# Where the turned operands of a chunked two-way scan stand among its level products

### Which function is being tuned?

```
def step(S, inp):
    r_t, w_t, k_t, v_t, a_t, b_t = inp
    Sa = jnp.einsum('bhij,bhj->bhi', S, a_t)
    S = S * w_t[:, :, None, :] + Sa[..., None] * b_t[:, :, None, :] + v_t[..., None] * k_t[:, :, None, :]
    y = jnp.einsum('bhij,bhj->bhi', S, r_t)
    return S, y
```

### What does the change do?

- The turned operands are taken in the order `bt`, `vb`, `kt`. The two groups of `bt` stand on PE between the pair products and level 1. One group stands at the end of each of the levels 1 to 4, behind both second products: `vb` of direction 0, `vb` of direction 1, `kt` of direction 0, `kt` of direction 1. They are written to bank 1 in place of bank 3. ACT copies them out at the same places of its order.
- The second products go to the upper half of bank 0, whose lower half has the first products.
- DVE makes a direction's first inverse block before it masks its pairs, and one drain is gone.
- At levels 2 to 4 `rates` runs for both directions behind the updates and transposes of both.
- SP waits for another count before it loads the next `vb`, after the new order of the groups.

```diff
-        TOKENS = {2: ((0, 0), (1, 0)), 3: ((0, 1), (1, 1)), 4: ((0, 2), (1, 2))}
+        TOKENS = {0: ((0, 0), (1, 0)), 1: ((0, 1),), 2: ((1, 1),), 3: ((0, 2),), 4: ((1, 2),)}
...
-                            sp.wait_ge(tok_psum[d], NTOK * (g - 1) + 1)
+                            sp.wait_ge(tok_psum[d], NTOK * (g - 1) + 2)
...
+                def tokens(g, l):
+                    for dt, q in TOKENS.get(l, ()):
+                        if q == 0:
+                            pe.wait_ge(masks_ready[dt], 2 * g + 1)
+                        else:
+                            pe.wait_ge(tok_read[dt], NTOK * g + q)
+                        if q == 1:
+                            pe.wait_ge(vb_in[dt], 16 * g + 16)
+                        x = (bt, vb, kt)[q][dt]
+                        for i in range(NI):
+                            ins = turned(at_bank(dt, 1, i), x[:, i])
+                        ins.then_inc(tok_psum[dt], 1)
...
+                    tokens(g, 0)
                     for l in range(1, NL + 1):
...
-                        for dt, q in TOKENS.get(l, ()):
-                            if q == 0:
-                                pe.wait_ge(masks_ready[dt], 2 * g + 2)
-                                pe.wait_ge(vb_in[dt], 16 * g + 16)
-                            else:
-                                pe.wait_ge(tok_read[dt], NTOK * g + q)
-                            x = (vb, bt, kt)[q][dt]
-                            for i in range(NI):
-                                ins = turned(at_bank(dt, 3, i), x[:, i])
-                            ins.then_inc(tok_psum[dt], 1)
                         for d in range(2):
                             pe.wait_ge(prod_ready[d], NPR * g + l)
                             for i in range(NI):
-                                x = prod(d, l)[:, i]
-                                ins = heads(packed(at_bank(d, 1, i, C // 2), l), x, half_of(invT[d][:, i], l, d == 0))
+                                ins = heads(packed(at_bank(d, 0, NI + i, C // 2), l), prod(d, l)[:, i],
+                                            half_of(invT[d][:, i], l, d == 0))
                             ins.then_inc(xax_psum[d], 1)
+                        tokens(g, l)
...
-                        mask_pairs(d, bm, 0)
                         v.tensor_tensor(inv[d], pair_banks(d, 0).rearrange("p (a w b) -> p a w b", w=2, b=C)[:, :, 0],
                                         lvl[:, d, 0:1, :].broadcast_to([P, NI, C]), ALU.mult)
-                        v.drain()
+                        mask_pairs(d, bm, 0)
...
-                            v.tensor_tensor(x, x, packed(bank(4 * d + 1, W // 2), l), ALU.add)
+                            v.tensor_tensor(x, x, packed(ps[:, 4 * d * 512 + W // 2:4 * d * 512 + W], l), ALU.add)
...
-                            if more and 2 <= l <= 4:
+                        if more and 2 <= l <= 4:
+                            for d in range(2):
                                 rates(g + 1, d, l - 2)
```

More of the change, by code:

```diff
@@ L965, in decays, with keep_tokens @@
                     act.activation(cum, cum, ACT.Exp, scale=(DECAY if d == 0 else -DECAY)).then_inc(exp_ready[d], 1)
+                def keep_tokens(g, l):
+                    for dt, q in TOKENS.get(l, ()):
+                        act.wait_ge(tok_psum[dt], NTOK * g + q + 1)
+                        act.copy(flat((tokb, tokv, tokk)[q][dt]), bank(4 * dt + 1)).then_inc(tok_read[dt], 1)
                 def step(g):
+                    keep_tokens(g, 0)
                     for l in range(1, NL + 1):
@@ L972, in step @@
                                      packed(bank(4 * d, W // 2), l)).then_inc(prod_ready[d], 1)
[L973 to L976, removed]
+                        keep_tokens(g, l)
                     for c in range(2):
```

### What does the profiler show before the change?

The page is one execution under the profiler, slowest core; times in us unless marked ns, Lnnn a source line. Parts: engine busy times, 40 slices in busy tenths (PEclk is TensorE's granted clock), DMA queues, the critical chain, the costliest instruction groups (busy, mean ns, idle before and its releaser), DMA issues. The chain is left out here.

```text
span 2927.0 us, 83909 instructions
## 1 busy us (share of the span) xinstructions
PE 2645.4 (90%) x36096; PEld 2097.0 (72%) x36096; DVE 1965.9 (67%) x3190; ACT 1397.1 (48%) x2105; POOL 301.6 (10%) x251
## 2 busy tenths in 40 slices
PE   5999988995999998996964999999999999999994
PEld 3455544664888888894534888888888888888882
DVE  3244157786556565545138888988888888888882
ACT  3111145773222122222133666766667676677663
POOL 0000000002111131112200100000000100010100
PEclk8999998997889889897987999999999999999997
DMA  3113124003111222106326999999999999999984
GB/s 125 38 43 134 43 116 196 1 1 80 53 46 46 70 58 54 46 4 232 122 86 220 320 320 346 325 321 327 328 323 330 323 320 322 346 323 321 327 283 160
DMA packets 283471, 547.41 MB, mean 187 GB/s; under 512 B 13376, under 2 KB 97088, under 8 KB 283168
## 3 DMA queue, kind: packets, MB, share of 16 engines
q1 hardware_dynamic: 274320, 508.63, 49.4%
q0 software_dynamic: 8848, 34.08, 4.4%
HBM read 490.24 MB, written 52.43 MB: 185 GB/s over the span
## 5 line engine op out<-in xcount | busy, mean ns | idle before, releaser
L1726 DVE SCALAR_TENSOR_TENSOR arena<-arena 128x1024 f16<-128x1024 f32 x768 | 898.2, 1219 | 44.3 <-ACT arena L1671 43.0
L1623 PE MATMUL ps<-arena 128*128 128x160 f16 x12288 | 854.2, 233 | 5.4 <-DVE arena L1735 3.1
L1623 PEld LDWEIGHTS ps<-arena 128*128 128x128 f16 x12288 | 850.8, 98 | 8.9 <-DVE arena L1735 3.2
L1671 ACT ACTIVATE arena<-arena 128x1024 f16<-128x1024 f32 x768 | 760.1, 1049 | 90.8 <-PE ps L1651 90.4
L878 PE MATMUL ps<-arena 64*64 64x32 f32 (+2 forms) x11520 | 475.7, 236 | 70.7 <-DVE arena L1065 30.5
L878 PEld LDWEIGHTS ps<-arena 64*64 64x64 f32 x11520 | 449.1, 147 | 81.9 <-DVE arena L1065 38.6
L1641 PE MATMUL ps<-arena 128*128 128x512 f16 x1536 | 342.6, 379 | 0.0
L387 PE MATMUL ps<-arena 128*128 128x512 f16 (+1 forms) x1584 | 285.7, 344 | 0.7 <-ACT arena L236 0.7
L1641 PEld LDWEIGHTS ps<-arena 128*128 128x128 f16 x1536 | 145.0, 98 | 177.0 <-DVE arena L1726 6.3
L387 PEld LDWEIGHTS ps<-arena 128*128 128x128 f16 x1584 | 154.9, 98 | 131.7 <-ACT arena L236 1.2
L1692 ACT ACTIVATE arena<-ps 128x160 f32<-128x160 f32 x256 | 77.7, 304 | 252.8 <-PE ps L1623 252.7
(11 more groups left out here) (227 smaller groups left out, 2777.2 us busy)
## 6 DMA issues: line engine op xcount, KB each, us to landing
arena<-w_gate SPq DMA_DIRECT2D x128, 1024.0 KB, 6.5
arena<-w_up SPq DMA_DIRECT2D x128, 1024.0 KB, 6.7
arena<-w_down SPq DMA_DIRECT2D x128, 1024.0 KB, 6.9
arena<-feat SPq DMA_DIRECT2D x120, 256.0 KB, 4.6
feat<-arena SPq DMA_DIRECT2D x20, 640.0 KB, 3.0
arena<-w_in SPq DMA_DIRECT2D x21, 512.0 KB, 3.8
arena<-tokens SPq DMA_DIRECT2D x20, 512.0 KB, 4.0
feat<-arena POOLq DMA_DIRECT2D x1, 7680.0 KB, 22.8
```

Source lines behind the costliest of these rows:

```text
L1623: ins = pe.matmul(ps[:, o:o + SLOTS], part(4 * c + 2 * w + k // 4, pw) [:, k % 4, f * P:(f + 1) * P], xT2[:, px, k], start=(k == 0 and i = ...
L1671: act.activation(split[k % SPLIT][:, q * PW:(q + 1) * PW], ring[k % RING][:, q * PW:(q + 1) * PW], ACT.Copy, scale=W_SCALE).then_inc(w_hi, 1)
L1726: v.scalar_tensor_tensor(split[k % SPLIT][:, WCH + q * PW:WCH + (q + 1) * PW], ring[k % RING][:, q * PW:(q + 1) * PW], W_SCALE, split[k % ...
```

### What were the times without the change?

| | us |
|---|---|
| median of three runs | 2928.87 (2924.75 to 2931.72) |
| the profiled execution | 2928.77 |
| its span (first to last instruction) | 2927.0 |
| the scan within the span | 712 to 1318 |

### What was expected?

The scan was taken as bound by PE, its order in the levels and half-rate clock: ten steps of about 49.7 us make 497.5 for 600.8, 103 less, so 2826, with hand-overs 2828; range 2814 to 2845, extended to 2865.

### What happened to the run time?

Change in run time: -2.7%.

The changed kernel takes 2845.11 us (median of four, 2841.82 to 2858.42) beside 2926.81 for the kernel before: a ratio of 0.9729, 95% interval 0.9694 to 0.9765. The profiled execution took 2841.82 us, its span is 2839.6, 87.4 less than before.

A forecast was written before the change was run, and what follows sets the result against it.

The forecast's parts named there:

- Opening ... nothing lost, 0.1 gained: Start of a step: `bt` groups fill PE's idle time, first update at T+10.2 in place of T+10.34.
- 1.03 + 4 x 1.02 = 5.1 us: PE's time for one level, a turned group and four product groups without waits, in place of 6.92 us.
- no break from the pairs to the first chunk: PE without idle time through opening and levels, so full clock; some 5.1 us a step gained from the clock.
- a cold start of the first step: The scan starts cold, so the first step was given 1 us more.
- The wait for POOL between levels 1 and 2: PE waits for POOL's level 2 mask of direction 1, ready T+13.4, wanted T+13.2: 0.2 us once a step.
- The first chunk, 6.35: From level 5's update to the first chunk's outputs: 6.35 us at full clock, in place of 7.86 in step 3.
- hand-overs: Allowance of 0.2 to 0.3 us a step between PE's groups that no row shows yet, moving 2826 to 2828.
- the turned operands wouldn't keep the clock up: Rival: slow stretches stay, only the order pays, about 2876 us, or 2850 with half of them gone; 14 in 100.
- dense levels might run at half rate: Rival: level products with one turned group don't hold full clock, 20 us a step slower, some 3025 us; 5 in 100.
- A new wait in the levels: Rival: ACT's turned-group copy or the group's own wait holds PE, 0.6 us a level, 24 us, 2852; 6 in 100.
- Not on the path: Rival: the update-to-second-product chain sets the level, so moving PE's filler changes nothing, 2929 us; 2 in 100.
- bank 0 shared by both products costs nothing: First and second products in one bank: taken at nothing, at most 0.37 us a level, 18 us in all.

The follow-up runs named there:

- mask first: The changed kernel, but DVE masks a direction's pairs before its first inverse block, as in the kernel before: 2813.71 us, ratio 0.9616.
- mask first and POOL by level: The changed kernel with the pairs masked before the first inverse block and POOL masking level 2 of both directions ahead of later levels: 2808.13 us, ratio 0.9596.
- POOL by level: The changed kernel, but POOL masks level 2 of both directions ahead of the later levels: 2836.84 us, ratio 0.9704.
- the run with the group in the middle: The changed kernel, but the turned group of levels 1 to 4 stands between first and second products: 2903.03 us, ratio 0.9934.
- POOL late: The changed kernel, but POOL waits for each direction's first inverse block and transpose, and masks level 2 of both directions before later levels: 2816.21 us, ratio 0.9634.
- rates between: The changed kernel, but `rates` stands behind each direction's own update on DVE again: 2852.24 us, ratio 0.9739.

### Why was the prediction right, and where it was off?

Direction and range held, and so did the mechanism in the main: PE's order sets the levels, and with dense levels most of the half-rate time is gone. By the prediction's own split, the order gave 55.0 - 49.3 = 5.7 us a step, for 5.3 forecast, and the clock 3.5 for 5.1 forecast, as the falls that were left cost 50.9 - 49.3 = 1.6. The time came 17 us above the forecast, by terms that went both ways, and that they nearly cancel is luck. From T of step 0 to T of step 9 it forecast 448 us, and 1174.10 - 715.70 = 458.4 were measured, where 1259.86 - 716.17 = 543.7 had been. The parts of the 10:

- *"Opening ... nothing lost, 0.1 gained"* is the step that failed. The first update came at T+11.53, not T+10.2: 1.33 x 9 = 12 us. The prediction counted the swap as a drain saved and as POOL's later start, and didn't ask which instructions would now run at the same time. In the kernel before, DVE's read of PSUM covered most of POOL's first instruction; the swap put the add of two SBUF operands there. The trace of before had the sign of it: this add (line 1051) took 1.03 us there for 512 elements a partition, as shown under "mask first", and `rates`, of the same size, 0.65. The Trainium skill, in "SBUF — State Buffer", section "Who interferes with whom", says that a VectorE instruction with two SBUF inputs contends with a GpSimd instruction that reads SBUF, and that one with at most one SBUF input, outside the two-port modes, doesn't. The runs agree: 1.80 us when the two start together, 0.99 when 0.69 us of PSUM work stands in between, 0.69 with POOL kept away. It is a rule that spoke against this part of the change, and the prediction missed it.
- *Levels, "1.03 + 4 x 1.02 = 5.1 us"*, was mis-sized. A group of 32 records takes 0.93 us when the next follows at once, so that a level is 4.67. The four levels took 18.9 us in step 8 in place of 20.6: 1.7 x 9 = 15 us better. The 1.02 had been read off rows which end in a wait, their tail included.
- *Clock.* "no break from the pairs to the first chunk" didn't hold: in step 3 the first point left 0.20 + 0.64 us of idle time, and POOL's masks for level 2 another 0.46. Six stretches at half rate were left in the nine steps, five of 3.4 us and one of 13.65 in step 5, 30.7 us in all. At the length of step 8 the nine steps would have been 14.6 us shorter, and 13.4 of that lie in the six steps with such a stretch. Run "mask first and POOL by level", without that idle time, has 1.00 over its scan.
- 12 - 15 + 14.6, less the 1 us allowed for a cold start of the first step, which had no stretch at half rate, is 10.6, for the 10 found. The wait for POOL between levels 1 and 2, taken at 0.2 us, makes that level 4.93 us, 0.26 above the others; without the wait, in "POOL by level", it takes 4.47. The first chunk, 6.35, and the rest of the step, 12.55, came within 0.05.
- Behind the scan, 1614.5 us went by after the issue of `w_out` in this profile and 1609.0 before. Nothing there is changed, and the profiles of the experiments have 1608 to 1614: so the span shows 87 of the 93 us that the scan gained. These 5.5 us, and the 3.3 by which the median stands above the profiled execution, less the 2 that the forecast allowed for hand-overs, make up the other 7 of the 17.

Of the rivals, that the turned operands wouldn't keep the clock up, and that dense levels might run at half rate, fall as a rule: the levels with one group run at 1.00 in step 8. In one step of the nine they came true for a while: in step 5 the clock stayed at 0.50 for 13.65 us in which PE was busy throughout, with levels of 8.39 and 6.72 us, and the runs don't show why. The Trainium skill's rule on transposes ("TensorE: Matmul & The Clock Gate", Part 4) doesn't show on these products with the identity: the scan of "mask first and POOL by level", with six groups in each step, stands at 1.00. "A new wait in the levels", for ACT's copy or the group's own wait, didn't come: in the changed kernel's levels PE waits for POOL alone, 0.46 us in step 3, a wait that the forecast itself had at 0.2. "Not on the path" falls by the run with the group in the middle.

What the runs leave unsplit is the share of the two groups of `bt` that moved to the opening; no run puts them back alone. That bank 0 shared by both products costs nothing fits the dense level rows, and wasn't tried by itself.

### What carries over to other kernels?

Before two instructions of one engine are swapped, look at what the other engines start on the signals between them: here a free-looking swap on VectorE put an add of two SBUF operands on top of a GpSimd instruction, and undoing it gained 31 us by the medians beyond the 82 that the change won. Filler for TensorE belongs where TensorE would wait, at the end of a dependent level, and not in front of work that is ready. Where the clock falls after short idle stretches, price each of them at more than its length: 1.3 us a step became 64 us in ten.

### What did the runs show of the hardware that had not been expected?

An add of two SBUF operands on VectorE ended 0.54 to 0.55 us after the GpSimd instruction that it met, whenever it had been issued (0.99, 1.80 and 1.81 us long, 0.69 alone), while transposes (0.71) and operations with one operand in PSUM (0.69) kept their time beside GpSimd. GpSimd gave way in turn: its nine masks took 11.56 us with an add among them, and 11.11 in the run that kept the adds apart ("POOL late"). So the add waited for the instruction in flight and got in ahead of the next.

TensorE's clock fell though no idle stretch ahead of it was longer than 0.64 us (the changed kernel's step 3), and stayed at 1.00 over a whole scan once the stretches in the opening were gone; but with the same stretches it did not fall in steps 0, 2 and 8. Once down, it could stay down under dense work: 13.65 us in step 5 of the changed kernel, and 30.7 us, through four levels, in step 5 of "rates between". What decides either is not shown. In the runs with dense openings TensorE also stood still up to 1.0 us at a time with nothing in the trace to name what ended it, 0.8 to 2.8 us in all in a scan; what that is stays open.
